# A layer kernel's prologue: x in two transfers, four weight tiles ahead of the small parameters, remainders of x on two engines

**Profile.** How to read it: one execution, slowest core, us unless ns; L and a number is a source line. 1 busy time by engine, 2 the same in 40 slices (tenths; PEclk the granted TensorE clock), 3 DMA queues, 4 the chain that set the end, 5 groups by cost and what they waited for, 6 DMA issues and landing times.

```text
span 2146.5 us, 42214 instructions
## 1 busy us (share of the span) xinstructions
PE 1794.4 (84%) x17850; PEld 1354.5 (63%) x17851; DVE 853.5 (40%) x1387; ACT 690.2 (32%) x952; POOL 196.5 (9%) x172
## 2 busy tenths in 40 slices
PE   5999999999999999998977786666666666666699
PEld 5899999999878888887753443333333333333367
DVE  2364455554455444454432332222222222222274
ACT  3356555666564334333320110000101010100173
POOL 4332232232200000000000000000000000000000
PEclk8999999999999999999989999898988999998899
DMA  8455554444446555555849999999999999999972
GB/s 166 118 143 133 137 137 117 133 129 130 136 138 196 190 190 188 195 196 210 321 199 379 422 426 426 426 425 426 427 426 426 426 425 427 427 426 426 425 266 89
DMA packets 258898, 593.01 MB, mean 276 GB/s; under 512 B 31514, under 2 KB 171034, under 8 KB 225306
## 3 DMA queue, kind: packets, MB, share of 16 engines
q1 hardware_dynamic: 258842, 592.19, 74.1%
HBM read 590.07 MB, written 2.10 MB: 276 GB/s over the span
## 4 chain that ended last, share of the span: by engine, by line
PE 56%; DMA 34%; ACT 3%; SPq 2%; DVE 2%; issue 1%; DVEq 1%; ACTq 1%
DMA ring<-in_w_e_down 33%; PE bank L715 21%; PE bank L511 15%; PE bank L901 4%; PE bank L959 4%; PE bank L874 2%; ACT ring L1013 1%; SPq L301 1%; PE bank L623 1%; PE bank L860 1%; ACT L1013 1%; PE bank L920 1%; PE bank L851 1%; DVEq L1328 1%; ACT wh L1013 1%
## 5 line engine op out<-in xcount | busy, mean ns | idle before, releaser
L1013 ACT ACTIVATE wh<-ring 128x2048 fp32r<-128x2048 f32 x156 | 298.4, 1913 | 238.3 <-DMA ring<-in_w_in 117.9
L874 PE MATMUL bank<-ring,mo 128*32 128x128 f32 x6144 | 213.9, 299 | 142.0 <-DMA ring<-in_w_e_up 119.2
L1013 ACT ACTIVATE mo<-bank 128x128 f32<-128x128 f32 (+5 forms) x232 | 72.4, 322 | 720.5 <-PE bank L888 312.3
L874 PEld LDWEIGHTS bank<-ring,mo 128*32 128x32 f32 x6144 | 185.3, 120 | 185.7 <-DMA ring<-in_w_e_up 148.3
L1546 DVE TENSOR_TENSOR wl<-ring,wh 128x2048 fp32r<-128x2048 f32 x86 | 197.0, 2291 | 218.9 <-ACT wh L1013 218.9
L901 PE MATMUL bank<-ring,mo 128*32 128x512 f32 x1024 | 163.2, 771 | 89.0 <-DMA ring<-in_w_e_down 82.8
L466 POOL TENSOR_TENSOR wl<-ring,wh 128x512 fp32r<-128x512 f32 x132 | 170.2, 1321 | 367.6 <-ACT wh L1013 367.6
L511 PE MATMUL bank<-xh,wh 128*128 128x256 f32 x1088 | 162.6, 298 | 2.1 <-ACT xh L1013 2.1
L511 PE MATMUL bank<-xl,wh 128*128 128x256 f32 x1088 | 157.5, 291 | 3.5 <-POOL xl L453 3.5
L1714 DVE TENSOR_TENSOR x_tok<-x_tok,bank 128x512 f32<-128x512 f32 x256 | 158.1, 679 | 0.0
L901 PEld LDWEIGHTS bank<-ring,mo 128*32 128x32 f32 x1024 | 33.9, 126 | 184.5 <-DMA ring<-in_w_e_down 95.0
(11 more groups left out here) (353 smaller groups left out, 2341.4 us busy)
## 6 DMA issues: line engine op xcount, KB each, us to landing
ring<-in_w_e_down SPq DMA_DIRECT2D x64, 2048.0 KB, 26.2
ring<-in_w_e_up SPq DMA_DIRECT2D x64, 2048.0 KB, 26.5
ring<-in_w_in SPq DMA_DIRECT2D x116, 1024.0 KB, 5.5
ring<-in_w_e_gate SPq DMA_DIRECT2D x32, 2048.0 KB, 30.2
xnT<-in_w_e_gate SPq DMA_DIRECT2D x16, 2048.0 KB, 29.7
mo<-in_w_e_gate SPq DMA_DIRECT2D x16, 2048.0 KB, 34.1
ring<-in_w_out SPq DMA_DIRECT2D x16, 1024.0 KB, 5.2
ring<-in_w_ple_gate SPq DMA_DIRECT2D x8, 2048.0 KB, 14.7
```

Of the source, the lines that this page charges most:

```text
L874: m = mm(bank[b][32 * j:32 * j + 32, 0:P], xw[:, 8 * (i % 2) + k, :], m_gu[piece][:, k, j * P:j * P + P], start=(i % 2 == 0 and k == 0), s ...
L1013: return act.activation(out, in_, func, **kw)
```

**Old kernel.**

| what | value |
|---|---|
| median of 3 runs | 2143.38 us (2142.77 to 2148.49) |
| the profiled execution, its span | 2148.23 us, 2146.5 us |
| TensorE busy over the span | 1794.4 us (84%) |
| ScalarE, VectorE, GpSimd busy | 690.2, 853.5, 196.5 us |
| TensorE busy in 0 to 70 us, seven stretches of 10 us | 0.00, 4.92, 4.88, 9.59, 8.07, 9.26, 6.24 us |
| granted clock in the same stretches | 1.00, 1.00, 0.72, 0.76, 1.00, 0.83, 0.94 |
| TensorE busy in 70 to 110 us, of 40 us | 40 us |
| sixteen products of 256 columns in tile 1 (from 36.23 us) | 2.08 us |

**Task.**

```python
xn = rms_norm(x, mix_norm[i])
proj = xn @ w_in[i]
(aq, ak, av, bq, bk, bv, c_qkv, c_a, c_b, c_z, g_a, g_b, g_c) = jnp.split(proj, split_at, axis=-1)
...   # sliding-window attention, stick-breaking attention, gated DeltaNet; their gated sum
x = x + merged @ w_out[i]
x = x + hierarchical_moe(rms_norm(x, ffn_norm[i]), ...)   # 32 experts, top 2 of one group
x = x + sigmoid(rms_norm(x, ple_norm[i]) @ w_ple_gate[i]) * (p[i] @ w_ple_proj[i])
```

**Modification.** x comes in two transfers with a semaphore each; its norm, transposes and rounding run half by half. All four prologue tiles are requested ahead of the small parameters. GpSimd forms the remainders of the first half of x, VectorE those of the second and of tile 0. TensorE runs tiles 0 to 3 in a row, with `ksw_ss` between 2 and 3, then `rows_bc`, `ab` and the transposes of the values; the transposes of `ab` move behind the first quarter of the first head tile, and the later small products move by one quarter. ScalarE's order follows.

```diff
         @block.sync
-            sp.dma_start(x_tok[:], x.rearrange("a (t p) n -> p (a t) n", p=P)).then_inc(sem("x_in"), 16)
+            for t in range(TT):
+                sp.dma_start(x_tok[:, t, :], x.rearrange("a (t p) n -> p (a t) n", p=P)[:, t, :]).then_inc(sem(f"x_in{t}"), 16)
...
-            for s, c in enumerate((SWK, SWK + P)):
+            for s, c in enumerate((SWK, SWK + P, SWV, SWV + P)):
                 sp.dma_start(slot[s], w_in_v[:, :, c:c + P]).then_inc(sem(f"full{s}"), 16)
...
-            for s, c in enumerate((SWV, SWV + P)):
-                sp.dma_start(slot[2 + s], w_in_v[:, :, c:c + P]).then_inc(sem(f"full{2 + s}"), 16)
...
         # GpSimd
-            lo(0, 0)
-            for i in range(8):
-                t, k = i // 4, 4 * (i % 4)
-                pool.wait_ge(*event("x_hi", i + 1))
-                pool.tensor_tensor(xl[:, k:k + 4, t * P:t * P + P], xnT[:, k:k + 4, t * P:t * P + P],
-                                   xh[:, k:k + 4, t * P:t * P + P], ALU.subtract).then_inc(sem("x_lo"), 1)
+            for k in range(0, KT, 4):
+                pool.wait_ge(*event("x_hi", k // 4 + 1))
+                pool.tensor_tensor(xl[:, k:k + 4, 0:P], xnT[:, k:k + 4, 0:P], xh[:, k:k + 4, 0:P], ALU.subtract)\
+                    .then_inc(sem("x_lo0"), 1)
             lo(1, 1)
...
         # TensorE
                     if parts == 1 and i == KT:
-                        pe.wait_ge(*event("x_lo", 8))
+                        pe.wait_ge(*event("x_lo0", 4))
+                        pe.wait_ge(*event("x_lo1", 4))
...
             for g in range(2):
-                tile(bank[0][:, g * S:g * S + S], g, g, ("w_lo", g + 1)).then_inc(sem("tile_mm"), 1)
+                tile(bank[0][:, g * S:g * S + S], g, g, ("w_lo" if g else "v_lo", 1)).then_inc(sem("tile_mm"), 1)
+            tile(bank[1][:, 0:S], 2, 2, ("v_lo", 2)).then_inc(sem("tile_mm"), 1)
+            pe.wait_ge(*event("ksw_sq", 1))
+            mm(bank[2][:], ones[:], sq_sb, start=True, stop=True).then_inc(sem("ksw_ss"), 1)
+            tile(bank[1][:, S:2 * S], 3, 3, ("v_lo", 3)).then_inc(sem("tile_mm"), 1)
             pe.wait_ge(*event("small_in", 16 * SMALL))
...
             m.then_inc(sem("abT"), 1)
-            pe.wait_ge(*event("abT_sb", 1))
-            pe.wait_ge(*event("rb", 1))
-            for t in range(TT):
-                m = pe.transpose(bank[6][:, 64 + 16 * t:80 + 16 * t], abT[0:16, t * P:t * P + P], ident[0:16, 0:16])
-            m.then_inc(sem("ab_tok"), 1)
-            for g in range(2):
-                tile(bank[1][:, g * S:g * S + S], 2 + g, 2 + g, ("v_lo", g + 1)).then_inc(sem("tile_mm"), 1)
-            pe.wait_ge(*event("ksw_sq", 1))
-            mm(bank[2][:], ones[:], sq_sb, start=True, stop=True).then_inc(sem("ksw_ss"), 1)
             pe.wait_ge(*event("v_raw", 1))
...
             pe.wait_ge(*event("kT_sw", 1))
-            pe.wait_ge(*event("v_raw", 1))
-            for q in range(4):
+            dense(0, 0)
+            pe.wait_ge(*event("abT_sb", 1))
+            pe.wait_ge(*event("rb", 1))
+            for t in range(TT):
+                m = pe.transpose(bank[6][:, 64 + 16 * t:80 + 16 * t], abT[0:16, t * P:t * P + P], ident[0:16, 0:16])
+            m.then_inc(sem("ab_tok"), 1)
+            for q in range(1, 5):
                 dense(0, q)
             pe.wait_ge(*event("g", 1))
...
         # ScalarE
-            act.wait_ge(*event("x_in", 16))
             act.wait_ge(*event("eps", 1))
-            mean_squares("x_rms")
+            for t in range(TT):
+                act.wait_ge(*event(f"x_in{t}", 16))
+                f(dump, x_tok[:, t, :], ACT.Square, accum_out=rs2[:, t:t + 1])
+                act.drain()
+                inverse_root(rs2[:, 4 + t:5 + t], rs2[:, t:t + 1], 1.0 / D).then_inc(sem("x_rms" if t else "x_rms0"), 1)
...
+            x_hi(0)
             hi(-1, 0)
+            x_hi(1)
             hi(-1, 1)
-            for i in range(8):
-                t, k = i // 4, 4 * (i % 4)
-                act.wait_ge(*event("xnT", i + 1))
-                f(xh[:, k:k + 4, t * P:t * P + P], xnT[:, k:k + 4, t * P:t * P + P], ACT.Copy).then_inc(sem("x_hi"), 1)
             hi(-1, 2)
             hi(-1, 3)
+            act.wait_ge(*event("tile_mm", 2))
+            f(sq_sb, bank[0][:], ACT.Square).then_inc(sem("ksw_sq"), 1)
+            act.wait_ge(*event("ksw_ss", 1))
+            inverse_root(r_sb, bank[2][:], 1.0 / P).then_inc(sem("ksw_rt"), 1)
+            act.wait_ge(*event("tile_mm", 4))
+            f(sq_dn, bank[1][:], ACT.Copy).then_inc(sem("v_raw"), 1)
+            hi(0, 0)
             act.wait_ge(*event("abT", 1))
             f(abT[0:16, :], bank[7][0:16, 0:S], ACT.Copy).then_inc(sem("abT_sb"), 1)
...
         # VectorE
+            x_norm(0)
             dve.wait_ge(*event("ng_in", 16))
-            evac_T(xnT, "xnT", ng)
+            for i in range(8):
+                t, k = i // 4, 4 * (i % 4)
+                if i == 2:
+                    x_norm(1)
+                dve.wait_ge(*event("xnT_in", i + 1))
+                tt(xnT[:, k:k + 4, t * P:t * P + P], bank[2 + i % 4][:].rearrange("p (k n) -> p k n", k=4),
+                   bc(ng[:, k:k + 4].unsqueeze(2), [P, 4, P]), ALU.mult).then_inc(sem("xnT"), 1)
+            for k in range(0, KT, 4):
+                dve.wait_ge(*event("x_hi", 5 + k // 4))
+                tt(xl[:, k:k + 4, P:S], xnT[:, k:k + 4, P:S], xh[:, k:k + 4, P:S], ALU.subtract).then_inc(sem("x_lo1"), 1)
...
+            lo(0, 0)
             lo(2, 2)
             lo(3, 3)
```

More of the change, by code:

```diff
@@ L96, in hybrid_trunk @@
             ("pool_step", ("iota", "ident", "consts")),
-            ("pe_step", ("rows_bc", "abT", "ab_tok", "ksw_ss", "vT", "gc", "lT_mm", "logits", "pT_mm", "counts", "slots")),
-            ("act_step", ("x_rms", "abT_sb", "ksw_sq", "ksw_rt", "v_raw", "vt_sw", "ab_sp", "gc_exp", "x1_rms", "gexps")),
+            ("pe_step", ("ksw_ss", "rows_bc", "abT", "vT", "ab_tok", "gc", "lT_mm", "logits", "pT_mm", "counts", "slots")),
+            ("act_step", ("x_rms0", "x_rms", "ksw_sq", "ksw_rt", "v_raw", "abT_sb", "vt_sw", "ab_sp", "gc_exp", "x1_rms", "gexps")),
             ("dve_step", ("eps", "rb", "kT_sw", "ab_v", "g", "gc_sb", "maxes", "chosen", "pT", "windows",
@@ L105, in hybrid_trunk @@
             base[f"ufull{b}"] = (f"full{b}", 16 * (1 + 2 * NH))
-        base["u_hi"], base["u_lo"] = ("w_hi", PRO + 8 * NH), ("v_lo", 4 * NH + 1)
+        base["u_hi"], base["u_lo"] = ("w_hi", PRO + 8 * NH), ("v_lo", 4 * NH + 2)
         for b in PL_PIECE:
@@ L543, in dense @@
                     pe.wait_ge(*event("raw", 8 * h + s - 1))
-                m = tile(bank[s % 2][:, 0:S], s % PAIRS, 8 * h + s + PRO, ("v_lo", 4 * h + s // 2 + 3) if s % 2 == 0 else ("w_lo", 4 * h + s // 2 + 3),
+                m = tile(bank[s % 2][:, 0:S], s % PAIRS, 8 * h + s + PRO, ("v_lo", 4 * h + s // 2 + 4) if s % 2 == 0 else ("w_lo", 4 * h + s // 2 + 2),
                          q % 4, 4, hold)
@@ L688, in _ @@
             mm(bank[7][:, 16:32], sufc, gt[:, 4, :], start=True, stop=True).then_inc(sem("gc"), 1)
-            for q in range(4, 32):
+            for q in range(5, 32):
                 dense(0, q)
-                if q % 2 == 1 and q // 2 - 2 < 8:
-                    i = q // 2 - 2
+                if q % 2 == 0 and q // 2 - 3 < 8:
+                    i = q // 2 - 3
                     pe.wait_ge(*event("diag", i + 1))
@@ L709, in unit @@
                     if j == 16 and u == 1:
-                        pe.wait_ge(*event("w_lo", 4 * NH + 3))
+                        pe.wait_ge(*event("w_lo", 4 * NH + 2))
                     elif j == 16:
@@ L1027, in _ @@
             load_exp_ln()
[L1029 to L1034, removed]
-            act.wait_ge(*event("x_in", 16))
-            act.wait_ge(*event("eps", 1))
-            mean_squares("x_rms")
+            act.wait_ge(*event("eps", 1))
+            for t in range(TT):
[3 more added lines that the diff above has]
+                inverse_root(rs2[:, 4 + t:5 + t], rs2[:, t:t + 1], 1.0 / D).then_inc(sem("x_rms" if t else "x_rms0"), 1)
             def hi(h, s):
@@ L1044, in hi, with x_hi @@
                 f(wh[p][:], slot[p], ACT.Copy).then_inc(sem("w_hi"), 1)
+            def x_hi(t):
+                for k in range(0, KT, 4):
+                    act.wait_ge(*event("xnT", 4 * t + k // 4 + 1))
+                    f(xh[:, k:k + 4, t * P:t * P + P], xnT[:, k:k + 4, t * P:t * P + P], ACT.Copy).then_inc(sem("x_hi"), 1)
+            x_hi(0)
             hi(-1, 0)
+            x_hi(1)
             hi(-1, 1)
-            for i in range(8):
-                t, k = i // 4, 4 * (i % 4)
-                act.wait_ge(*event("xnT", i + 1))
-                f(xh[:, k:k + 4, t * P:t * P + P], xnT[:, k:k + 4, t * P:t * P + P], ACT.Copy).then_inc(sem("x_hi"), 1)
             hi(-1, 2)
             hi(-1, 3)
+            act.wait_ge(*event("tile_mm", 2))
[5 more added lines that the diff above has]
+            hi(0, 0)
```

(12 more changed lines are left out.)

**After the run.** The kernel now needs 0.72% less time.

The changed kernel takes 2130.56 us (median of 4 runs, 2128.30 to 2132.58), the kernel before 2145.05 us in the same comparison (2142.77 to 2148.49). The ratio is 0.9928, 95% interval 0.9915 to 0.9940: about 15 us, or 0.7%, faster.

A forecast was written before the change was run, and what follows sets the result against it. TensorE was taken to set the pace until the first head tile: four pauses gone gave 14.8 us, plus about 2 for fewer slow passes, less 1 for the unforeseen, capped near 18. Forecast 2127.5 us, range 2123 to 2136.

The forecast's parts named there:

- The start of tile 0: First product of tile 0 on TensorE: near 19 us instead of 23.74, with x in halves; 4.8 us gained.
- four pauses that go: TensorE ahead of the first head tile: tile 0's start 4.8, remainders of x 3.5, rb 2.7, v_raw 3.8; 14.8 us.
- The three other pauses: TensorE's waits ahead of the first head tile for remainders of x (3.47 us), rb (2.67) and v_raw (3.76) all go.
- The slow passes after pauses: First sixteen products after a TensorE pause take 3.34 instead of 2.08 us; fewer pauses add about 2 us gain.
- The small parameters: Arrive at about 44.5 us instead of 36.50, hidden while TensorE is busy with four tiles until about 46 us.
- The bound by the head tile's weights: Next tile's weights arrive no earlier than 49.45 us, plus a 1.9 us copy; at most about 18 us gained.
- something unforeseen: Allowance in the sum of gains ahead of the first head tile: 1 us taken off.
- The rival for slower: Granted clock falls in the long head stage, costing over 20 us, giving about 2150 us; slower had chance 0.03.

**Why the prediction was right, and which of its terms were off.**

**The main cause.** TensorE reaches the first head tile 17.0 us earlier (52.58 instead of 69.59 us) because its start moved from 23.74 to 19.67 us, three pauses of 3.47, 2.67 and 3.76 us, in which it waited for other engines, went, and the way between was 3.0 us shorter, 2.0 us of it slow passes. Behind it TensorE was busy almost without a gap, so 15.7 us of the lead still stood at the experts' weights (third `up` load, 1113.80 instead of 1129.54 us), and the kernel became faster by 0.72% (ratio 0.9928, 0.9915 to 0.9940), about 15 us. The forecast was 2127.5 us, the time 2130.56; 1.7 us of the difference is that the kernel before took 2145.05 us in this comparison and 2143.38 where the forecast started from.

**The gain takes the new order and the shared remainders together.** The prediction added the gains of the parts. The sum holds for the whole, not for the parts:

| kernel | first head tile starts, us | ratio to before |
|---|---|---|
| before | 69.59 | 1 |
| order of transfers and products alone | 65.45 | 0.9985 (0.9975 to 0.9996) |
| order and x in halves, remainders of x and of tile 0 all on GpSimd | 65.92 | 0.9997 (0.9988 to 1.0007) |
| x in halves and shared remainders, order as before | 69.57 | 0.9992 (0.9983 to 1.0002) |
| all three | 52.58 | 0.9928 (0.9915 to 0.9940) |

The last row is from the comparison with 2145.05 us; in that of the three rows above it the kernel before took 2147.34 us.

With the order as before, the earlier start only made TensorE wait 4.77 us for the small parameters, 0.87 us for their remainder and 3.44 us for rb, VectorE's copy of the parameter rows, which came at 50.73 us as ever. With the new order and GpSimd still alone on the remainders of x, it waited 7.36 us for them, and 12.76 us when x also came in halves. Each wait stood behind the other, so removing one showed the next. That x must come in halves is not shown, as no run left this part alone out; an estimate from the rows is that it gives the 4.1 us of the earlier start (23.74 less 19.67 us).

**The start of tile 0** was put at 19 us and came at 19.67 us: 4.1 us gained instead of 4.8. The first half of x was in use at 5.83 us, the whole before at 8.83. The prediction counted this start among four pauses that go; the pause right before tile 0 grew, from 2.06 to 3.03 us, and only the start moved.

**The three other pauses** (for the remainders of x; for rb, VectorE's copy of the parameter rows; and for v_raw, ScalarE's copy of the values) went as forecast, 9.9 us in all.

**The slow passes after pauses** were put at about 2 us. Ahead of the head tile the passes of sixteen products gave 2.0 us: five ran over the usual 2.08 us before, by 4.8 us in all, and two now, by 2.8 us. The transposes of the values, which also stood behind a pause, gave 0.4 us more, and the first pass of the head tile 0.8 us (3.17 us to the next pass before, 2.41 now). So this term was about 1 us too small.

**The small parameters** were expected at about 44.5 us, hidden behind the four tiles until about 46 us. They were there at 43.95 us, and TensorE came to them at 46.39 us without a pause. The margin is thin: in the execution with eight small later products put back to their old place, tile 0 ran at the full clock (1.00), and TensorE came earlier and stood 0.68 us for the parameters and 0.92 us for their remainder.

**The bound by the head tile's weights** (about 18 us) held: they were rounded from 49.82 us on, and the head tile started at 52.58 us behind other products. It was a bound and not the cause: with the new order alone, which requests the weights in the same sequence, the head tile began at 65.45 us. Nor was the old 49.45 us a firm limit: with those eight small products put back, the weights were rounded from 48.66 us on.

**What the sum mis-sized.** It took 1 us off for something unforeseen; the loss was about 2.0 us (1.05 us at the third head tile, and 1.49 instead of 0.56 us at the seventh), and the diff held its reason. The change moves eight small products, which multiply diagonals that VectorE writes, one quarter of a tile later. With these products alone put back, the first pause was absent and the second 0.39 us. At the third head tile VectorE is no later with the change: its remainder begins 15.75 us after the first head tile's start, against 15.72 with the products put back. TensorE comes to it with two of these products done instead of three, and stands idle where the third ran. At the seventh VectorE itself is later (46.71 against 43.64 us after that start), as its order has it read the last of these products first, for which it waited 4.73 us. The total came near the forecast in part by luck: the start was put 0.7 us too high, the slow passes about 1 us and the loss 1 us too low.

**What the reasoning left out.** GpSimd and VectorE slow each other. With the new order alone, GpSimd's eight subtractions for x took 13.96 us instead of 9.86, single ones 3.31 instead of 1.27 us, in the run in which VectorE formed two weight remainders, each from two SBUF operands, in between (25.2 to 30.8 us). The Trainium skill, SBUF — State Buffer, section "Who interferes with whom", states that a VectorE instruction with two SBUF inputs contends with a GpSimd instruction that reads SBUF, and that the order of issue decides which of the two blocks; these lengths agree with it. In the changed kernel the two engines still meet:

```profile
20.98 11.08 DVE L1352 TENSOR_TENSOR wl<-ring,wh 128x2048 fp32r<-128x2048 f32 x3
```

```profile
21.49 6.22 POOL L446 TENSOR_TENSOR wl<-ring,wh 128x2048 fp32r<-128x2048 f32 x1 [2.79 <-ACT wh L1011]
```

GpSimd's remainder of tile 1, begun while VectorE's first was running, takes 6.22 us instead of 4.55; VectorE's second, begun while GpSimd's was running, takes 6.61 us instead of 2.28. TensorE waits for neither. So taking remainders off GpSimd is worth more than the pause of before showed: 13.3 us at the head tile (52.58 against 65.92 us), and not 3.47 us, once the tiles come early. That number holds the remainders of half of x and of tile 0's weights together, with GpSimd's order, in which tile 0's came first.

**The rival for slower**, a falling clock in the long head stage with over 20 us lost, did not come: the granted clock was 1.00 in each stretch from 30 to 600 us (of 10 us up to 70 us, of 40 to 100 us behind it) and 0.944 over the execution, against 0.945 before.

**What to carry to other kernels.**

Ahead of a stage that keeps one engine full, list every pause of that engine, and for each also the next event that would hold it: removing one of a chain of waits may give nothing (0.0 us at the head tile here) and all of them 17 us. When weights arrive earlier, ask which engines now work at the same time; here two subtracting engines met, and with the new order alone the critical one took 4.1 us longer. When small products are moved, see what stands behind their results in the other engines' order, and which wait they had filled: one quarter of a tile cost 2 us.

**What the hardware showed beside.**

The granted clock at the start of tile 0 differs between executions with the same work up to there: in the stretch from 20 to 30 us it was 0.71 in the changed kernel and 1.00 in the one with the eight small products put back. The windows (stretch, its length, busy time with instruction counts of TensorE, its weight loads, VectorE, ScalarE and GpSimd, then granted clock, DMA share, GB/s), first of the changed kernel, then of the other:

```profile
20.00:30.00 10.00, 10.00 (x64) 10.00 (x64) 10.00 (x5) 5.14 (x3) 6.22 (x1) 0.71 0.69 115
```

```profile
20.00:30.00 10.00, 10.00 (x86) 10.00 (x85) 10.00 (x5) 5.12 (x3) 6.24 (x1) 1.00 0.60 110
```

TensorE had come out of a pause of 3.03 and of 3.36 us. The first two passes took 6.95 us in the one (3.78 + 3.17) and 4.26 us in the other (2.18 + 2.08), a difference of 2.7 us that is not the change's. By the Trainium skill, TensorE: Matmul & The Clock Gate, Part 1, the clock has two levels, 1.2 and 2.4 GHz, and the warm-up varies from run to run; the passes of up to 3.78 us beside 2.08 us are in keeping with that.
